# Fewer weight tiles on order at the end of a weight stream

**Profiler page.** How to read it: one execution, slowest core, us unless ns; L and a number is a source line. 1 busy time by engine, 2 the same in 40 slices (tenths; PEclk the granted TensorE clock), 3 DMA queues, 4 the chain that set the end, 5 groups by cost and what they waited for, 6 DMA issues and landing times.

```text
span 699.0 us, 6860 instructions; the slowest of 8 cores (696.3 to 699.0 us)
## 1 busy us (share of the span) xinstructions
PE 595.1 (85%) x2950; PEld 223.4 (32%) x2950; DVE 120.7 (17%) x193; ACT 77.1 (11%) x137; POOL 149.4 (21%) x203
## 2 busy tenths in 40 slices
PE   1876999998999999999999999779977997666575
PEld 0222333332333344433455553223332322111121
DVE  3010322000031100000000003104949202000100
ACT  1030200000200252000113211200000100000000
POOL 5205000000195010032011101973844300000000
PEclk9998999999999999999999999999999999999999
DMA  8999999999999999999999999999999999999994
GB/s 252 331 342 330 333 330 339 332 335 330 343 337 331 338 338 337 337 312 338 339 338 332 338 336 339 336 336 332 333 337 340 335 337 337 335 331 345 335 332 164
DMA packets 32238, 229.82 MB, mean 329 GB/s; under 512 B 4016, under 2 KB 4160, under 8 KB 4688
## 3 DMA queue, kind: packets, MB, share of 16 engines
q1 hardware_dynamic: 31104, 226.86, 96.3%
q0 software_dynamic: 208, 1.60, 0.7%
q10 hardware_dynamic: 896, 0.93, 0.7%
HBM read 229.10 MB, written 0.27 MB: 328 GB/s over the span
## 4 chain that ended last, share of the span: by engine, by line
PE 47%; DMA 46%; DVE 3%; POOL 2%; issue 1%; SPq 0%; ACT 0%; POOLq 0%
DMA raw<-in_stream 43%; PE acc L566 18%; PE acc L600 14%; DMA raw<-in_w_out 3%; PE acc L579 3%; DVE own_w L1257 2%; PE side L709 2%; PE side L672 2%; PE acc L589 2%; PE acc L583 1%; PE side L700 1%; PE acc L573 1%; PE acc L786 1%; POOL own_z L1480 0%; POOL own_t L1481 0%
## 5 line engine op out<-in xcount | busy, mean ns | idle before, releaser
L566 PE MATMUL acc<-raw,xs_prm 128*64 128x512 f32 x960 | 231.2, 614 | 36.4 <-DMA raw<-in_stream 31.4
L566 PEld LDWEIGHTS acc<-raw,xs_prm 128*64 128x64 f32 x960 | 62.1, 139 | 178.5 <-issue 117.7
L600 PE MATMUL acc<-raw,m_cols 128*128 128x512 f32 x128 | 62.7, 635 | 12.2 <-DMA raw<-in_stream 12.0
L600 PE MATMUL acc<-raw,x_own 128*128 128x512 f32 x96 | 48.3, 599 | 0.0
L600 PEld LDWEIGHTS acc<-raw,m_cols 128*128 128x128 f32 x128 | 24.4, 201 | 50.0 <-issue 42.2
L600 PE MATMUL acc<-raw,x_lo 128*128 128x512 f32 x64 | 34.1, 615 | 2.0 <-DMA raw<-in_stream 2.0
L429 POOL TENSOR_SCALAR stat<-stat 128x2 f32<-128x2 f32 (+2 forms) x5 | 1.0, 196 | 154.3 <-DVE stat L1171 108.0
L579 PE MATMUL acc<-raw,xs_prm 128*64 128x512 f32 x128 | 32.5, 610 | 0.7 <-DMA raw<-in_stream 0.7
L1378 POOL TENSOR_TENSOR tab<-decay,cosines 128x512 f32<-128x512 f32 x4 | 5.1, 1267 | 104.9 <-PE side L700 54.9
L1257 DVE TENSOR_TENSOR_SCAN own_w<-ssm_par,own_z 128x64 f32<-128x64 f32 x64 | 26.9, 496 | 2.1 <-POOL own_z L1461 2.1
L600 PEld LDWEIGHTS acc<-raw,x_own 128*128 128x128 f32 x96 | 17.6, 190 | 22.0 <-issue 21.9
(11 more groups left out here) (285 smaller groups left out, 516.0 us busy)
## 6 DMA issues: line engine op xcount, KB each, us to landing
raw<-in_stream SPq DMA_DIRECT2D x204, 1024.0 KB, 21.0
raw<-in_w_out SPq DMA_DIRECT2D x8, 1024.0 KB, 22.9
mem_rows<-in_mem SPq DMA_DIRECT2D x1, 2048.0 KB, 19.6
x_rest<-in_x_rest_t SPq DMA_DIRECT2D x1, 1536.0 KB, 27.1
bc<-in_ssm_bc POOLq DMA_DIRECT2D x1, 1536.0 KB, 14.8
xs_prm<-in_x_own_t SPq DMA_DIRECT2D x1, 600.0 KB, 6.6
bias<-line_dram ACTq DMA_DIRECT2D x2, 256.0 KB, 8.9
x_res<-in_x_own ACTq DMA_DIRECT2D x1, 256.0 KB, 9.3
```

The costliest lines, as they stand in the source:

```text
L566: last = pe.matmul(acc[half[h], g.banks[0], :], y[:, i, :], w[h], start=first, stop=final and not g.gate)
L600: last = pe.matmul(acc[:, b, :], a, w[k], start=kt == 0, stop=kt == g.kts - 1)
```

**Timings so far.**

| what | before |
|---|---|
| time, median of 3 runs | 701.49 us (701.26 to 703.16) |
| the profiled execution's own time | 700.83 us |
| its span on the slowest core (core 5) | 699.0 us |
| spans of the eight cores | 696.3 to 699.0 us |
| TensorE matmul busy | 595.1 us (85%) |
| DMA engines, mean busy share from 5% to 97% of the span | 90% or more in every slice |
| moved in that stretch | 312 to 345 GB/s |
| chain of work that ended last | PE 47%, DMA 46% |
| one tile of `in_stream`, issue to landing, median | 21.0 us |
| one tile of `in_w_out`, issue to landing, median | 22.9 us |

**Task.**

```python
xn = rmsnorm(x, norm_g[l])
memn = rmsnorm(mem, mem_norm_g[l])
(s_u, s_z, c_h, c_b, c_c, c_z, a_q, a_k, a_v, a_z, m_q, m_z) = jnp.split(xn @ w_in[l], split_at, axis=-1)
y_ssm = ssm_branch(...) * silu(s_z)
y_conv = conv_branch(...) * silu(c_z)
y_att = swa_branch(...) * silu(a_z)
y_mem = mem_branch(...) * silu(m_z)
merged = zeros_like(x)
for bi, yb in enumerate((y_ssm, y_conv, y_att, y_mem)):
    gate = sigmoid(xn @ w_merge[l, bi] + b_merge[l, bi])
    merged = merged + gate * (yb @ w_branch[l, bi])
x = x + merged @ w_out[l]
```

**Modification.** SyncE waits for one thing more before it orders a tile. In the last 48 tiles (t >= 164) it orders tile t only after tile t - 3 has landed, and in the last eight (t >= 204) only after tile t - 2 has landed. The eight buffers and the wait on TensorE stay as they are.

```diff
+LATE = (48, 8)
+ON_ORDER = (3, 2)
...
+        def landed(t):
+            return s_raw[t % RAW], (t // RAW + 1) * 16
+
...
             def load(t):
                 if t >= RAW:
                     sp.wait_ge(s_mm, UNITS * (t - RAW + 1))
+                if t >= TILES - LATE[0]:
+                    ahead = ON_ORDER[t >= TILES - LATE[1]]
+                    sp.wait_ge(*landed(t - ahead))
                 src = stream[t, :, 0:UNITS * UC] if t < shared else w_out[t - shared]
                 sp.dma_start(raw[:, t % RAW, :], src).then_inc(s_raw[t % RAW], 16)
```

**Outcome.** Run time went up by 0.55%.

| | before | changed |
|---|---|---|
| time, median of 6 runs | 702.24 us (701.26 to 703.16) | 706.71 us (704.60 to 719.98) |
| ratio | 1 | 1.0055 (95% interval 1.0039 to 1.0072) |
| mean core of the profiled execution | 697.6 us | about 702.1 us (cores 0 to 5) |

The change makes the kernel slower by 0.55%, 3.9 us. In some executions of every kernel two or more cores run at a lower clock and end over 1.5% later (two of the six of the changed kernel); the ratios, and the differences in us that are worked out from them, leave these executions out, and as the profiled one had cores 6 and 7 so (715.5 and 714.7 us), it is read on cores 0 to 5. Core 5, whose rows of before stand above, is shown here.

A forecast was written before the change was run, and what follows sets the result against it. The prediction took the kernel as bound by its weight stream, DMA engines always busy at 332 GB/s. Idle 5.1 us, less 1.2 for an uneven last tile and 1.2 for gaps, gave 2.7 us less: 698.8 us, range 696.8 to 702.3.

The forecast's parts named there:

- the ceiling of the gain: End of the stream, up to the last landing: 5.1 us of idle DMA engines on average, the most the change could save.
- an uneven last tile: Last tile of the stream: engines still ending apart there were estimated to keep 1.2 us of the 5.1 us.
- the waits: Last eight tiles: gap between a landing and the next packets, charged at 0.15 us a tile, 1.2 us.
- the price of two on order: Last eight tiles: one tile, 3.16 us, covers the gap for lagging engines, not quite for leaders; 0.15 us each, 1.2 us.
- the 1.7 us wait of the small store: The store's wait, a small transfer, taken to bound the gap between a landing and the next packets.
- the gain itself, 3.9 us: End of the stream: leaders held back, laggards get more rate, all end closer together; 5.1 us idle, 1.2 us kept.
- strongest way to the other side: Last 48 tiles: landing to next packet over 3.2 us, stream halts; 10.8 us lost, 708 us; slower by over 0.3%: 0.12.

**Why the prediction was wrong.**

The prediction was 698.8 us, 2.7 us less than before, with a range up to 702.3 us; measured were 706.71 us, 0.55% more. It took 5.1 us of idle DMA engines at the end of the stream as the ceiling of the gain, kept 1.2 us of that for an uneven last tile, and charged 1.2 us for the waits.

**The main cause: with two tiles on order the stream runs slower.** With the two-tile limit alone taken out of the change, so that three on order hold for all of the last 48 tiles, the kernel takes 0.9988 (0.9969 to 1.0006) of the time before; the change itself takes 1.0055 (1.0039 to 1.0072). The two-tile limit thus costs 4.7 us, 0.6 us on each of eight tiles (the two ratios are of two chips, each beside the kernel before). In the changed kernel's trace the last eight tiles take 3.58 us each on core 5, the ones before them 3.1 us: 0.5 us more. With a limit in the last eight tiles alone, on one chip, three on order take 1.0000 (0.9986 to 1.0013) and two 1.0074 (1.0049 to 1.0100): 5.1 us, part of which is a deeper dip as the queue falls from eight tiles to two (238 GB/s against 296 from 650 to 660 us).

**The step that failed first is the price of two on order.** The prediction set 0.15 us a tile, 1.2 us for eight; the comparison above gives 0.6 us, 4.7 us for eight, and two on order in all of the last 48 tiles cost 16.0 us, 0.33 us a tile. The gap was bounded by the 1.7 us wait of the small store, and that bound was near: with one tile on order the mean engine stood still for 1.9 us a tile. What was wrong was to set 3.16 us of queued work against it and call the gap nearly covered. Two things were left out. The wait is on the last of 16 engines: under the two-tile limit the first landing of a tile comes 1.4 us before the last (tiles 206 to 211, cores 0 to 5), so that engine has about 1.7 us of work left when the order goes out, less than the 1.9 us of the gap (the mean engine, 0.9 us ahead of the last, has 2.2 us). The Trainium skill, page DMA: Bandwidth & Descriptors, section on why a DMA increments its semaphore by 16, says that the engines of one transfer finish independently and only the full count means that all has landed. The traces agree: the 16 landings of one tile come up to 7.5 us apart in the mean of tiles 168 to 203 of the kernel before. And the first packets after a gap are slow: with one tile on order the first 16 took 0.75 us each, the last 64 0.31 us. Idle engines are thus at most half of the loss: with two on order in the last 48 tiles the rate from 620 to 680 us was 309 GB/s at a share of 0.95, against 336 at 1.00 with three, and the changed kernel moved 293 GB/s at 0.96 from 670 to 690 us (cores 0 to 5). The rest is packets that take longer, and what makes them longer stays open.

**The second step that failed is the gain itself, 3.9 us.** That the engines end apart, and that the limit makes them end together, was right. But the kernel before loses 3.7 us against its full rate between 670 us and the last landing (mean of the cores, from the bytes moved), and one with three on order in the last 48 tiles or in the last eight still loses 1.8 us. That is 1.9 us saved, not 3.9: the 5.1 us were those of core 5, which loses 4.9 us by the same measure where the mean core loses 3.7; the engines still working ran a quarter faster, so idle time is not lost in full; and 1.8 us stay where 1.2 were expected. And the 1.9 us had been paid already. In the kernel before, the first and the last landing of a tile lie 3.8 us apart in tiles 8 to 49 and 7.5 us in tiles 168 to 203. When the limit sets in after hundreds of microseconds with eight on order, the leading engines stop there until the others have caught up (2.7 us apart in the changed kernel), and those can't take up all the rate that is freed. With the limit from tile 164 on, 520 to 560 us moved 321 and 329 GB/s, where a kernel still without a limit moved 340 and 339: 0.58 MB, 1.7 us. With the limit from tile 204 on, 650 to 670 us moved 296 and 306 GB/s, where one held to three from tile 16 on moved 336 and 345: 0.79 MB, 2.3 us. The uneven end is moved, not removed. For the change, 1.9 us saved, 1.7 us paid where the limit sets in and 4.7 us for two on order come to 4.5 us more, near the 3.9 measured. Only where the engines are never let apart is it saved: with three on order from tile 16 on there is no dip, the landings stay 2.6 us apart, and the time is 0.9977 (0.9964 to 0.9991) of before, 1.6 us less.

**What held.** Three on order move the stream as fast as eight: 339.0 GB/s against 339.4 to 340.1 from 560 to 640 us. TensorE did not set the pace of the last tiles: on core 5 of the changed kernel the chain runs from landing to landing up to 696 us. The prediction's strongest way to the other side, a stream that halts between tiles, was nearest in mechanism. It laid 0.6 us on each of the last eight tiles, near the 0.5 to 0.6 measured, and 0.15 us on each of 40 tiles with three on order, which cost nothing once the engines were together; so its 10.8 us and 708 us were too many.

**What to carry to other kernels.**

A wait on landings that limits the queue needs cover for the whole way from a landing to the next packets, counted from the last of the engines and with its slow first packets: here 1.9 us of gap with tiles of 3.1 us wanted two tiles still queued when the next is ordered (three on order), and one was not enough. Idle engines at the end of a stream are a debt that built up over the stream; before pricing a cure, ask whether it stops the debt from growing or only calls it in earlier. When a limit is tried, look at the stretch where it sets in as well as at the end, and at GB/s, not only at the share of busy time.

**What was not expected of the hardware.**

- DMA share and rate part when the queue is short: core 5 of the changed kernel has 297 GB/s at a share of 0.98, where before it had 332 at 1.00. The packets take longer. Where the queue runs dry they do so at the start: with one tile on order the first 16 packets of a tile took 0.75 us each, the last 64 0.31 us. Why is open.
- With gaps between tiles a core reaches 442 GB/s in single microseconds, against 336 to 340 when all stream. The Trainium skill, page DMA: Bandwidth & Descriptors, section on where 436 GB/s comes from, puts the ceiling of the ports at 435 GB/s and that of a core's share of HBM at about 358. The 336 to 340 GB/s lie under the second as it says; the 442 lie a little over the first, but windows of 1 us are coarse, as a packet's bytes count where it starts.
- The cores part when only two tiles are on order: with two in the last eight tiles the slowest core lies 3.7 us behind the mean core (697.4 against 693.7), with three in the same place 1.4 us (691.7 against 690.3), and 1.6 us in the kernel before. Some 2 of the 5.1 us are this. In the one execution profiled, 1.7 us of the slowest core's time were its last product at a granted clock of 0.56; why its tiles landed later is open.
- A wait for the stream can cost twice. TensorE, mostly idle before the last tile, had a granted clock of 0.50 to 0.58 for the last product: 2.71 us on core 5 of the changed kernel and 3.3 to 3.7 us on all cores with one tile on order, where every core of the kernel before took 1.96 us at a granted clock of 1.00.
